# Hybrid decoder step: plain transposes of the chunk outputs, the inverse row sums moved to the output block, and six of 64 groups of value pages weighed by VectorE

## The chip, the cores and the metric

The kernel runs on one core of a Trainium2 chip. The metric is the time of one execution on the device, in microseconds; lower is better. A page of the profile shows one execution, with the engines named PE (TensorE), DVE (VectorE), ACT (ScalarE), POOL (GpSimd) and SP (SyncE, which issues most of the transfers).

## The reference, cut to what matters

```python
def fox_prompt(q, k, v, logf):          # 8 heads of 64, SEQ = 2048, causal
    s = einsum('bqhd,bkhd->bhqk', qi, k) * scale + cq[..., None] - ck[..., None, :]
    p = softmax(where(mask, s, -inf))
    return einsum('bhqk,bkhd->bqhd', p, v)

def fox_sample(q, k_new, v_new, logf_new, k_past, v_past, logf_past):
    # 8 sequences, each with 32 pages of 128 past rows, gathered through a page table
    ...
    o = einsum('bhqk,bkhd->bqhd', p, v_all)

def mem_attention(q_m, mem_k, mem_v):   # 4 heads of 64 over 256 memory tokens
    ...

def mix_out(y_conv, y_fox, y_mem, out_norm_g, w_out):
    y = concat([_normalize(y_conv), _normalize(y_fox), _normalize(y_mem)])
    return (y * out_norm_g) @ w_out
```

Around this lie an input projection ahead and a SwiGLU block behind; both are untouched in what they compute. All of it is float32.

## The kernel before, in words

The program is a row of stages with a barrier between them: `project_all`, `attend`, `combine`, `gate_up`, `down`. The change touches `attend` and `combine`.

`attend` is laid out in slots, 373 of them. Each engine walks through the same slots in the same order, with its own part of each, and its queue is in order. A head of the prompt attention is 40 slots (units of 128 keys by up to 512 queries, in four chunks of 512 queries), a memory head 8. For one unit PE transposes four 128x128 blocks of the probabilities into a PSUM bank (L1425), ACT copies the bank as the high half (L1486), DVE subtracts it for the low half (L1599), and three slots later PE multiplies both by the stacked values (L1414, L1415). There are three such banks, `ps_turned`, in rotation. When a chunk is complete, ACT copies its output (64 rows of the high values and 64 rows of the low ones, by 512 queries) to `o_t`, and two slots after the end PE brings it back to token rows and adds the two halves in one go, by a matmul with `fold`, two identities on top of each other (L1441). DVE takes the reciprocal of the row sums (L1605) and multiplies by it as it empties the bank (L1610). There are 48 chunks: 12 heads by four.

Beside this, POOL weighs the value pages of the eight sample sequences: 64 groups of four pages. Of each group it multiplies 128x2048 values by their probabilities (L1334), adds the two halves of the group (L1343), and adds the result to the sequence's sum (L1347; for the first group of a sequence the one addition L1341). SP issues the four transfers of group g at slot `page_slot(g)`, one group every 5.5 slots, and waits there until group g-3, whose buffer it is, has been added:

```python
def page_slot(g):
    return 0 if g < 3 else int((g - 3) * PACE) + SECOND_PAGES
```

Two of four convolution tiles are computed by POOL ahead of group 63, and two behind it. The store of the last one stands in SP's queue ahead of the load of the memory part of the first tile `y_first`, whose squares, root and normalisation end the stage.

`combine` walks over 16 tiles of 128 tokens and a tile of the samples. For a tile, ACT takes the sums of squares of the three groups (`square`), POOL the root (`root`, L1877, L1880), DVE normalises (`normalise`, L2001), PE transposes (L2135), and 48 matmuls with `w_out` follow; DVE adds the residual (L2015) and scales the turned rows (L2025). From tile 4 on POOL computes the convolution too (`conv`, L1863 to L1872), directly behind the root of the tile before.

## Time and profile before

| | |
|---|---|
| median of 3 runs | 2729.73 us |
| lowest and highest | 2722.56 and 2731.79 us |
| the profiled execution, first to last instruction | 2721.6 us |

No time beyond the span is given for the profiled execution itself; the nearest of the runs is 1 us above the span and the median 8 us above it. To read the rows below: a row of the view by groups gives the count, the busy time and the mean of one instruction, and behind the bar the idle time of the engine just before them. A row of the timeline gives start, duration, engine, line and tiles.

### The profile page before, as it was taken

Reading aid. Unit: us, or ns where it says so; the run is one execution under the profiler, and the core shown is the slowest. Engines: PE = TensorE matmul, PEld = TensorE weight load, DVE = VectorE, ACT = ScalarE, POOL = GpSimd, SP = SyncE. Lnnn points to the kernel's source line nnn. Section 1 sums busy time; section 2 is a strip of 40 time slices with the busy share of each in tenths; the row PEclk is TensorE's granted clock in tenths of the full one; section 3 lists DMA queues with packets and bytes.
Section 4 is the critical chain, followed back from the end, with each engine's and each line's share of the span. In section 5 each row is a group of like instructions: output and inputs, shape, how many; then the busy total and the mean of one; then the engine's idle time right before and its main releaser. Section 6 shows DMA issues by size and latency. Waiting matters only on the chain. (4 is left out here: it accounts for less than half of the span.)

```text
span 2721.6 us, 42356 instructions
## 1 busy us (share of the span) xinstructions
PE 2611.8 (96%) x14722; PEld 2358.1 (87%) x14722; DVE 1950.3 (72%) x2561; ACT 1168.6 (43%) x2053; POOL 1733.3 (64%) x1004
## 2 busy tenths in 40 slices
PE   8999999889999998899999999999999999999998
PEld 7999899877777777777799998999999997888887
DVE  5366687588888888666587888787887784454564
ACT  4222321377777778533353334333433332232343
POOL 3487688489999999565656776677656660222232
PEclk9999999999999999999999999999999999999999
DMA  6587899666667676775635343534345536755564
GB/s 207 176 258 251 272 295 308 174 175 177 174 187 192 181 191 185 232 247 188 201 105 174 115 132 114 174 114 132 115 117 152 157 104 202 245 171 179 182 227 139
DMA packets 470965, 498.20 MB, mean 183 GB/s; under 512 B 172171, under 2 KB 359558, under 8 KB 469722
## 3 DMA queue, kind: packets, MB, share of 16 engines
q1 hardware_dynamic: 449970, 470.00, 57.5%
q10 hardware_dynamic: 20496, 24.45, 2.6%
q8 instruction: 118, 1.93, 0.3%
q0 software_dynamic: 288, 1.05, 0.1%
q14 instruction: 93, 0.76, 0.1%
HBM read 398.11 MB, written 94.16 MB: 181 GB/s over the span
## 5 line engine op out<-in xcount | busy, mean ns | idle before, releaser
L2792 PE MATMUL ps_gate_up<-h_hi,w_hi 128*128 128x344 f32 (+1 forms) x1584 | 510.3, 322 | 12.3 <-DVE h_lo L2658 12.1
L2793 PE MATMUL ps_gate_up<-h_lo,w_hi 128*128 128x344 f32 (+1 forms) x1584 | 508.2, 321 | 0.0
L2794 PE MATMUL ps_gate_up<-h_hi,w_lo 128*128 128x344 f32 (+1 forms) x1584 | 507.3, 320 | 0.0
L2792 PEld LDWEIGHTS ps_gate_up<-h_hi,w_hi 128*128 128x128 f32 x1584 | 299.8, 189 | 15.1 <-DVE h_lo L2658 14.0
L2794 PEld LDWEIGHTS ps_gate_up<-h_hi,w_lo 128*128 128x128 f32 x1584 | 300.3, 190 | 0.0
L2793 PEld LDWEIGHTS ps_gate_up<-h_lo,w_hi 128*128 128x128 f32 x1584 | 300.1, 189 | 0.0
L881 PE MATMUL ps_proj<-w_hi,h_lo 128*128 128x428 f32 (+1 forms) x800 | 283.3, 354 | 0.0
L1599 DVE TENSOR_TENSOR split_halves<-ps_turned,split_halves 128x512 fp32r<-128x512 f32 (+1 forms) x352 | 210.5, 614 | 63.0 <-ACT split_halves L1486 60.5
L2986 POOL TENSOR_TENSOR stock<-common 128x512 f32<-128x512 f32 x55 | 87.0, 1593 | 261.1 <-DMA common<-in_w_down 260.9
L2517 POOL TENSOR_TENSOR stock<-common 128x512 f32<-128x512 f32 x64 | 103.5, 1616 | 232.3 <-DVE w_lo L2643 232.3
L3188 PE MATMUL ps_down<-wd_hi,split_halves 128*128 128x512 f32 x616 | 241.4, 392 | 6.0 <-DVE wd_lo L3096 5.9
L3190 PE MATMUL ps_down<-wd_hi,act_lo 128*128 128x512 f32 x616 | 240.7, 391 | 0.0
L3189 PE MATMUL ps_down<-wd_lo,split_halves 128*128 128x512 f32 x616 | 240.7, 391 | 0.0
L1486 ACT ACTIVATE split_halves<-ps_turned 128x512 fp32r<-128x512 f32 (+1 forms) x352 | 185.9, 539 | 108.9 <-PE ps_turned L1425 94.6
L3034 ACT ACTIVATE split_halves<-stock 128x768 fp32r<-128x768 f32 (+2 forms) x114 | 83.3, 776 | 302.4 <-PE ps_down L3190 288.5
L1425 PE MATMUL ps_turned<-ident,probs 128*128 128x128 f32 x1216 | 194.1, 277 | 15.9 <-DVE split_halves L1599 10.1
L3112 DVE TENSOR_TENSOR acc<-acc,ps_down 128x512 f32<-128x512 f32 x96 | 62.3, 683 | 202.9 <-PE ps_down L3190 202.9
L1425 PEld LDWEIGHTS ps_turned<-ident,probs 128*128 128x128 f32 x1216 | 144.0, 140 | 59.4 <-DVE split_halves L1599 22.6
L2643 DVE TENSOR_TENSOR w_lo<-stock,w_hi 128x2048 fp32r<-128x2048 f32 x64 | 159.6, 2494 | 25.4 <-ACT w_hi L2566 25.4
L528 POOL TENSOR_TENSOR stock<-stock,q_row 128x2048 f32<-128x2048 f32 x32 | 158.6, 4961 | 24.8 <-DMA stock<-in_cache_k 24.8
L730 DVE TENSOR_REDUCE part_scores<-stock 128x32 f32<-128x2048 f32 x48 | 109.4, 2284 | 89.0 <-POOL stock L528 88.5
L1334 POOL TENSOR_TENSOR common<-common,lead 128x2048 f32<-128x2048 f32 x43 | 156.1, 3631 | 19.2 <-DMA common<-in_cache_v 19.2
(396 smaller groups left out, 7326.9 us busy)
## 6 DMA issues: line engine op xcount, KB each, us to landing
stock<-in_cache_k SPq DMA_DIRECT2D x192, 256.0 KB, 3.4
common<-in_cache_v SPq DMA_DIRECT2D x172, 256.0 KB, 3.1
stock<-act_combined SPq DMA_DIRECT2D x56, 704.0 KB, 4.2
common<-in_w_gate SPq DMA_DIRECT2D x33, 1024.0 KB, 5.4
common<-in_w_up SPq DMA_DIRECT2D x33, 1024.0 KB, 5.9
common<-in_w_down SPq DMA_DIRECT2D x44, 512.0 KB, 5.9
page_v<-in_cache_v SPq DMA_DIRECT2D x84, 256.0 KB, 3.0
common<-in_w_in SPq DMA_DIRECT2D x44, 428.0 KB, 4.7
```

The costliest lines, as they stand in the source:

```text
L528: pool.tensor_tensor(part, part, query, ALU.mult).then_inc(s.pool_done, 1)
L881: mm = pe.matmul(ps[:, bank, 0:w], a_lo, w_hi[:, d, :], start=False, stop=(j == 3 and d == 1))
L1425: turned = pe.transpose(out[:, r * P:(r + 1) * P], probs(u.head, QCH * u.ch + r, u.j * P, (u.j + 1) * P), c.ident[:])
L1486: act.activation(a.p_hi[:, m % PARTS, r0 * P:], ps_t[:, bank_of["unit", m], r0 * P:], ACT.Copy).then_inc(s.t_hi, 1)
L1599: dve.tensor_tensor(a.p_lo[:, m % PARTS, r0 * P:], ps_t[:, bank_of["unit", m], r0 * P:], a.p_hi[:, m % PARTS, r0 * P:].bitcast(F32), ALU.s ...
L2643: dve.tensor_tensor(shape(w_lo[g % 2][:, 0:4]), shape(combos_second if g == 1 else combo), shape(w_hi[g % 2][:, 0:4]).bitcast(F32), ALU.su ...
L2792: pe.matmul(acc, a_hi, h_hi[:, d, :], start=d == 0, stop=False)
L2793: pe.matmul(acc, a_hi, h_lo[:, d, :], start=False, stop=False)
L2794: mm = pe.matmul(acc, a_lo, h_hi[:, d, :], start=False, stop=d == H - 1)
L3188: pe.matmul(out, a_hi[:, n % 2, j, :], w_hi[:, slot, :], start=first, stop=False)
L3189: pe.matmul(out, a_hi[:, n % 2, j, :], w_lo[:, slot, :], start=False, stop=False)
L3190: mm = pe.matmul(out, a_lo[:, n % 2, j, :], w_hi[:, slot, :], start=False, stop=end)
```

## The change

It does four things.

1. Chunk outputs are brought back by four plain transposes with `ident` (out 128x512, high and low halves side by side) in place of four matmuls with `fold`, and DVE adds the halves as it empties the bank, by a `tensor_reduce` over a pair of elements that lie 64 apart.
2. The row sums are kept for all 12 heads (`inverse`), and DVE takes one reciprocal for each head. The rows of y are multiplied by the inverses later: the first tile by DVE at the end of `attend` (`first_scaled`, in two parts), tiles 1 to 15 by POOL in `combine` (`scale_heads`, 128x768), ahead of the sums of squares.
3. Of the groups 9, 17, 25, 33, 41 and 49, DVE weighs the pages, one page of 128x512 in each of the slots `page_slot(g)` + 8 to + 11, and POOL waits for all four before it adds.
4. Some small tiles are moved onto others to make room (`low`, `first_low`, `sums`, `small`, `wide`).

```diff
+    by_vector = range(9, 50, 8)
+    weigh_at = {page_slot(g) + 8 + j: (g, j) for g in by_vector for j in range(4)}
...
-                    pool.tensor_tensor(part..., part..., weights.unsqueeze(3).to_broadcast([P, 4, FH, HD]), ALU.mult).then_inc(s.weighed, 1)
-                    pool.wait_ge(s.weighed, g + 1)
+                    if g in by_vector:
+                        pool.wait_ge(s.page_weighed, 4 * (by_vector.index(g) + 1))
+                    else:
+                        pool.tensor_tensor(...).then_inc(s.weighed, 1)
+                        weighed += 1
+                        pool.wait_ge(s.weighed, weighed)
...
                         for r in range(QCH):
-                            mm = pe.matmul(out[:, r * HD:(r + 1) * HD], a.o_t[:, k % 2, r * P:(r + 1) * P], c.fold[:], start=True, stop=True)
-                        mm.then_inc(s.o_ready, 1)
+                            turned = pe.transpose(out[:, r * P:(r + 1) * P], a.o_t[:, k % 2, r * P:(r + 1) * P], c.ident[:])
+                        turned.then_inc(s.o_ready, 1)
...
-                                       accum_out=a.sums[:, parity, i:i + 1]).then_inc(s.probs, 1)
+                                       accum_out=a.inverse[:, piece.head, i:i + 1]).then_inc(s.probs, 1)
...
+                    if n in weigh_at:
+                        g, j = weigh_at[n]
+                        page = a.page_v[g % 3][:, j].rearrange("p (h d) -> p h d", d=HD)
+                        at = (4 * g + j) * FH
+                        if j == 0:
+                            dve.wait_ge(page_in[g % 3], 64 * (g // 3 + 1))
+                        dve.tensor_tensor(page, page, dec.scores[:, at:at + FH].unsqueeze(2).to_broadcast([P, FH, HD]), ALU.mult).then_inc(s.page_weighed, 1)
                     u = ended_at(n - 2)
                     if u:
-                        dve.reciprocal(a.inv[:, part], a.sums[:, parity, part]).then_inc(s.inverted, 1)
-                        dve.wait_ge(s.inverted, k + 1)
+                        halves = ps_t[:, bank_of["fold", k], :].rearrange("p (r s d) -> p r d s", r=QCH, s=2)
                         dve.wait_ge(s.o_ready, k + 1)
...
-                        dve.tensor_tensor(a.o_out[:, u.ch, :, :], ps_t[...], a.inv[:, part].unsqueeze(2).to_broadcast([P, QCH, HD]), ALU.mult).then_inc(s.o_out, 1)
+                        dve.tensor_reduce(a.o_out[:, u.ch, :, :], halves, AX.X, ALU.add).then_inc(s.o_out, 1)
+                        if u.ch == NT // QCH - 1:
+                            dve.wait_ge(s.probs, exp_index[u.head, NT - 1] + 1)
+                            dve.reciprocal(a.inverse[:, u.head, :], a.inverse[:, u.head, :]).then_inc(s.inverted, 1)
...
+                dve.wait_ge(s.mem_ahead, 16)
+                dve.wait_ge(s.inverted, FH + MH)
+                first_scaled(FH, FH + MH)
...
+                def scale_heads(k):
+                    own = y[k % 3][:, CW:].rearrange("p (h d) -> p h d", d=HD)
+                    pool.wait_ge(y_in[k % 3], y_landed(k))
+                    pool.tensor_tensor(own, own, c.inverse[:, :, k:k + 1].to_broadcast([P, FH + MH, HD]), ALU.mult).then_inc(s.y_scaled, 1)
...
+                scale_heads(1)
                 for k in range(N):
                     if k:
                         root(k)
+                    if 1 < k + 1 < NT:
+                        scale_heads(k + 1)
                     if CONVS <= k + 1 < NT:
                         conv(k + 1)
...
-                        act.wait_ge(y_in[k % 3], y_landed(k))
+                        act.wait_ge(s.y_scaled, k)
```

The order of the instructions on DVE around group 49, which is the last of the six, in the seventh head (in the program's order; `common` is the page buffer, `lead` holds the probabilities, `split_halves` the low halves of a unit). Before:

```order
L1591 TENSOR_TENSOR v_stacked<-stock,v_stacked 128x16x64
L1599 TENSOR_TENSOR split_halves<-ps_turned,split_halves 128x512
L1605 RECIPROCAL inverse<-row_sums 128x4
L1610 TENSOR_TENSOR o_out<-ps_turned,inverse 128x256
L1564 ISA probs,low<-ps_scores,stock 128x384
L1564 ISA low 128x1
L1599 TENSOR_TENSOR split_halves<-ps_turned,split_halves 128x512
L1564 ISA probs,low<-ps_scores,stock 128x512
L1564 ISA low 128x1
L1599 TENSOR_TENSOR split_halves<-ps_turned,split_halves 128x512 x2
```

The same place on DVE, now:

```order
L1608 TENSOR_TENSOR split_halves<-ps_turned,split_halves 128x512
L1616 TENSOR_TENSOR common<-common,lead 128x512
L1624 TENSOR_REDUCE o_out<-ps_turned 128x256
L1568 ISA probs<-ps_scores,stock 128x384
L1568 ISA probs 128x1
L1608 TENSOR_TENSOR split_halves<-ps_turned,split_halves 128x512
L1616 TENSOR_TENSOR common<-common,lead 128x512
L1568 ISA probs<-ps_scores,stock 128x512
L1568 ISA probs 128x1
L1608 TENSOR_TENSOR split_halves<-ps_turned,split_halves 128x512
L1616 TENSOR_TENSOR common<-common,lead 128x512
L1608 TENSOR_TENSOR split_halves<-ps_turned,split_halves 128x512
L1616 TENSOR_TENSOR common<-common,lead 128x512
```

Four multiplications with both inputs in SBUF stand between the units' subtractions now, and the last of them is behind the fourth subtraction.

On POOL, groups 48 and 49 and the start of group 50 before:

```order
L1334 TENSOR_TENSOR common<-common,lead 128x2048
L1341 TENSOR_TENSOR stock<-common 128x1024
L1334 TENSOR_TENSOR common<-common,lead 128x2048
L1343 TENSOR_TENSOR common<-common 128x1024
L1347 TENSOR_TENSOR stock<-stock,common 128x1024
```

and now:

```order
L1337 TENSOR_TENSOR common<-common,lead 128x2048
L1345 TENSOR_TENSOR stock<-common 128x1024
L1347 TENSOR_TENSOR common<-common 128x1024
L1351 TENSOR_TENSOR stock<-stock,common 128x1024
```

The second multiplication is gone, and the addition behind it waits for DVE.

In `combine`, POOL's order in the round of tile 3, before:

```order
L1880 TENSOR_TENSOR rstd<-rstd,minus_half 128x3
L1863 TENSOR_TENSOR stock<-conv_c_h 128x768
L1865 TENSOR_TENSOR stock<-stock 128x768
L1867 TENSOR_TENSOR conv_sum<-stock 128x256
L1869 TENSOR_TENSOR conv_sum<-conv_sum,stock 128x256
```

and now:

```order
L1912 TENSOR_TENSOR rstd<-rstd,minus_half 128x3
L1904 TENSOR_TENSOR y<-y,inverse_sums 128x768
L1889 TENSOR_TENSOR stock<-conv_c_h 128x768
L1891 TENSOR_TENSOR stock<-stock 128x768
L1893 TENSOR_TENSOR conv_sum<-stock 128x256
L1895 TENSOR_TENSOR conv_sum<-conv_sum,stock 128x256
```

The multiplication by the inverses has come between the root and the convolution.

## Rows read from the trace of the kernel before

**Rows 1.** The page's first part: busy time of each engine and its share of the span.

```profile
PE 2611.8 (96%) x14722; PEld 2358.1 (87%) x14722; DVE 1950.3 (72%) x2561; ACT 1168.6 (43%) x2053; POOL 1733.3 (64%) x1004
```

**Rows 2.** Windows in attend: stretch, length, busy time of PE, PEld, DVE, ACT, POOL.

```profile
588.00:1028.00 440.00, 413.12 (x2607) 343.56 (x2607) 382.37 (x751) 334.93 (x624) 430.22 (x155) 1.00 0.69 184
1028.00:1117.00 89.00, 79.24 (x567) 68.43 (x565) 68.72 (x112) 70.82 (x213) 86.49 (x44) 1.00 0.69 189
```

**Rows 3.** Waits of POOL from 588 to 1117: total, times, longest.

```profile
POOL page_v L1334 <- DMA page_v<-in_cache_v: 2.3, 1, 2.3
```

**Rows 4.** Timeline of attend's end: PE, POOL and SP.

```profile
1114.96 1.10 PE L1441 MATMUL ps_turned<-fold,stock 128*128 128x64 f32 x8
...
1116.51 0.72 POOL L1319 TENSOR_TENSOR page_v<-page_v 128x256 f32<-128x256 f32 x1
...
1117.63 0.43 SPq L1283 DMA_DIRECT2D lead<-mem  x1
```

**Rows 5.** Groups by line and form, 540 to 1125.

```profile
L1599 DVE TENSOR_TENSOR split_halves<-ps_turned,split_halves 128x512 fp32r<-128x512 f32 x256 | 173.4, 687 | 40.1 <-ACT split_halves L1486 37.8
L1334 POOL TENSOR_TENSOR common<-common,lead 128x2048 f32<-128x2048 f32 x43 | 156.1, 3631 | 19.2 <-DMA common<-in_cache_v 19.2
...
L1591 DVE TENSOR_TENSOR v_stacked<-stock,v_stacked 128x1024 fp32r<-128x1024 f32 x8 | 23.4, 2921 | 0.6 <-ACT v_stacked L1514 0.6
L1610 DVE TENSOR_TENSOR o_out<-ps_turned,inverse 128x256 f32<-128x256 f32 x48 | 20.4, 424 | 10.6 <-DVE inverse L1605 5.0 <-issue 4.3
L1552 DVE TENSOR_REDUCE low<-ps_scores 128x4 f32<-128x1024 f32 x16 | 19.4, 1214 | 0.2 <-PE ps_scores L1400 0.2
```

**Rows 6.** Timeline of PE's weight loads around one chunk output.

```profile
701.42 1.08 PEld L1441 LDWEIGHTS ps_turned<-fold,stock 128*128 128x128 f32 x8
...
702.43 0.19 PEld L1414 LDWEIGHTS ps_out<-split_halves,v_stacked 128*128 128x128 f32 x1
...
702.77 0.59 PEld L1425 LDWEIGHTS ps_turned<-ident,probs 128*128 128x128 f32 x4
...
703.33 0.19 PEld L1399 LDWEIGHTS ps_scores<-k_stacked,q_hi 128*128 128x128 f32 x1
```

**Rows 7.** Timeline of DVE and POOL around one split of the values.

```profile
904.21 3.62 POOL L1334 TENSOR_TENSOR common<-common,lead 128x2048 f32<-128x2048 f32 x1
...
904.41 4.51 DVE L1591 TENSOR_TENSOR v_stacked<-stock,v_stacked 128x1024 fp32r<-128x1024 f32 x1
...
907.91 3.24 POOL L1343 TENSOR_TENSOR common<-common 128x1024 f32<-128x1024 f32 x1
```

**Rows 8.** Timeline of POOL and DVE around group 49.

```profile
963.68 3.63 POOL L1334 TENSOR_TENSOR common<-common,lead 128x2048 f32<-128x2048 f32 x1
...
967.38 3.26 POOL L1343 TENSOR_TENSOR common<-common 128x1024 f32<-128x1024 f32 x1
...
968.31 0.68 DVE L1599 TENSOR_TENSOR split_halves<-ps_turned,split_halves 128x512 fp32r<-128x512 f32 x1
...
971.13 1.28 DVE L1599 TENSOR_TENSOR split_halves<-ps_turned,split_halves 128x512 fp32r<-128x512 f32 x2
```

**Rows 9.** Groups by line and form in combine, 1122 to 1350.

```profile
L1991 DVE TENSOR_TENSOR wo_lo<-common,wo_hi 128x1024 fp32r<-128x1024 f32 x6 | 7.1, 1222 | 1.8 <-ACT wo_hi L1928 1.8
...
L2041 DVE TENSOR_REDUCE sums<-lead 128x64 f32<-128x2048 f32 x1 | 4.1, 4123 | 0.0
```

**Rows 10.** Timeline of combine, one tile: POOL and DVE.

```profile
1193.86 1.84 POOL L1863 TENSOR_TENSOR stock<-stock 128x768 f32<-128x768 f32 x1
1193.93 5.17 DVE L2001 SCALAR_TENSOR_TENSOR y_normed<-lead,rstd,gain_out 128x256 f32<-128x256 f32 x3 [2.26 <-POOL rstd L1880]
...
1197.76 1.06 POOL L1867 TENSOR_TENSOR conv_sum<-stock 128x256 f32<-128x256 f32 x1
```

**Rows 11.** Waits of PE from 1150 to 1340: total, times, longest.

```profile
PE ps_turned L2135 <- DVE h_turned L2025: 3.8, 5, 1.5
```

**Rows 12.** Timeline of ACT at the start of combine: the first sum of squares.

```profile
1130.42 0.42 ACT L1940 ACTIVATE squares<-y 128x256 f32<-128x256 f32 x1 [1.68 <-DMA y<-mem]
```

More of the change, by code:

```diff
@@ L128, in finish_constants @@
     dve.tensor_copy(c.causal_r[:], causal[:])
-    dve.tensor_copy(c.fold[0:HD, :], c.ident[0:HD, 0:HD])
-    dve.tensor_copy(c.fold[HD:P, :], c.ident[HD:P, HD:P])
     for k in range(P // PAGES):
@@ L1333, in _ @@
                         pool.wait_ge(s.raised, 4)
-                    pool.tensor_tensor(part.rearrange("p a (h d) -> p a h d", d=HD), part.rearrange("p a (h d) -> p a h d", d=HD),
-                                       weights.unsqueeze(3).to_broadcast([P, 4, FH, HD]), ALU.mult).then_inc(s.weighed, 1)
-                    pool.wait_ge(s.weighed, g + 1)
+                    if g in by_vector:
+                        pool.wait_ge(s.page_weighed, 4 * (by_vector.index(g) + 1))
+                    else:
+                        pool.tensor_tensor(part.rearrange("p a (h d) -> p a h d", d=HD), part.rearrange("p a (h d) -> p a h d", d=HD),
+                                           weights.unsqueeze(3).to_broadcast([P, 4, FH, HD]), ALU.mult).then_inc(s.weighed, 1)
+                        weighed += 1
+                        pool.wait_ge(s.weighed, weighed)
                     if g % PGROUPS == 0:
@@ L1525, in _ @@
                         act.wait_ge(s.conved, 1)
-                        act.wait_ge(s.fox_ahead, 16)
+                        act.wait_ge(s.first_scaled, 1)
                         for m in range(2):
@@ L1565, in lows, with first_scaled @@
                                              a.neg_cum[:, piece.p0:piece.p1], -1.0, start, ALU.add, ALU.min, low).then_inc(s.min, 1)
+                def first_scaled(h0, h1):
+                    own = y_first[:, CW + h0 * HD:CW + h1 * HD].rearrange("p (h d) -> p h d", d=HD)
+                    dve.tensor_tensor(own, own, a.inverse[:, h0:h1, 0:1].to_broadcast([P, h1 - h0, HD]), ALU.mult).then_inc(s.first_scaled, 1)
                 dve.memset(a.q_lo[HD:P, :].bitcast(F32), 0.0).then_inc(s.low_zeroed, 1)
@@ L1600, in _ @@
                                           ALU.subtract).then_inc(s.t_lo, 1)
+                    if n in weigh_at:
[5 more added lines that the diff above has]
+                        dve.tensor_tensor(page, page, dec.scores[:, at:at + FH].unsqueeze(2).to_broadcast([P, FH, HD]), ALU.mult).then_inc(s.page_weighed, 1)
                     u = ended_at(n - 2)
                     if u:
-                        k, parity = chunk_index[u.head, u.ch], u.head % 2
-                        part = slice(QCH * u.ch, QCH * u.ch + QCH)
-                        dve.reciprocal(a.inv[:, part], a.sums[:, parity, part]).then_inc(s.inverted, 1)
-                        dve.wait_ge(s.inverted, k + 1)
+                        k = chunk_index[u.head, u.ch]
+                        halves = ps_t[:, bank_of["fold", k], :].rearrange("p (r s d) -> p r d s", r=QCH, s=2)
                         dve.wait_ge(s.o_ready, k + 1)
@@ L1609, in _ @@
                             dve.wait_ge(stored[u.ch], 16 * u.head)
-                        dve.tensor_tensor(a.o_out[:, u.ch, :, :], ps_t[:, bank_of["fold", k], 0:QCH * HD].rearrange("p (r d) -> p r d", d=HD),
-                                          a.inv[:, part].unsqueeze(2).to_broadcast([P, QCH, HD]), ALU.mult).then_inc(s.o_out, 1)
+                        dve.tensor_reduce(a.o_out[:, u.ch, :, :], halves, AX.X, ALU.add).then_inc(s.o_out, 1)
+                        if u.ch == NT // QCH - 1:
+                            dve.wait_ge(s.probs, exp_index[u.head, NT - 1] + 1)
+                            dve.reciprocal(a.inverse[:, u.head, :], a.inverse[:, u.head, :]).then_inc(s.inverted, 1)
+                    if n == last_chunk + 4:
+                        dve.wait_ge(s.fox_ahead, 16)
+                        dve.wait_ge(s.inverted, FH)
+                        first_scaled(0, FH)
+                dve.wait_ge(s.mem_ahead, 16)
+                dve.wait_ge(s.inverted, FH + MH)
+                first_scaled(FH, FH + MH)
                 dve.wait_ge(s.gain_ahead, 16)
@@ L1690, in combine @@
         ss, rstd = sb("sum_squares", [P, N, 3]), sb("rstd", [P, N, 3])
-        sm, ones_8 = sb("sums", [P, NS + NM]), sb("ones_8", [P, DB])
-        small, wide = sb("small", [P, 2, FH]), sb("wide", [P, DB, FH])
+        listed, at = c.pages[:].bitcast(F32), 0
+        sm, at = listed[:, at:at + NS + NM], at + NS + NM
+        ones_8, at = listed[:, at:at + DB], at + DB
+        small, at = listed[:, at:at + 2 * FH].rearrange("p (a h) -> p a h", a=2), at + 2 * FH
+        wide = listed[:, at:at + DB * FH].rearrange("p (b h) -> p b h", b=DB)
         h_out = sb("h_turned", [P, 2, DT, P])
@@ L1696, in combine @@
         names = ("w_in0 w_in1 w_in2 w_in3 w_hi w_lo gains conv_w_in conv_in0 conv_in1 y_in0 y_in1 y_in2 x_in0 x_in1 x_in2 st0 st1 st2 "
-                 "conv conv_step squared var rstd normed turned y_hi y_lo made res "
+                 "conv conv_step y_scaled squared var rstd normed turned y_hi y_lo made res "
                  "ahead h_st0 h_st1 gain_t_in x_squared x_var x_rstd x_normed h_turned h_made s_in v_in own_step state_done zeroed picked summed all_sum inverted m_made masked added link s_conv s_row last_done s_stored tokens_in tok_step t_step lead_hi lead_lo")
@@ L3231, in decoder_step @@
                   page_before=y_first[:, 0:P], seq_of_page=early_sb("seq_of_page", [P, 2, DB]),
-                  fold=early_sb("fold", [P, HD]), ones=early_sb("ones", [P, 1]),
-                  pages=early_sb("pages", [1, DB * PAGES], I32), page_index=early_sb("page_index", [P, 2], U32),
+                  inverse=early_sb("inverse_sums", [P, FH + MH, NT]), ones=early_sb("ones", [P, 1]),
+                  pages=early_sb("pages", [P, DB * PAGES], I32), page_index=early_sb("page_index", [P, 2], U32),
                   gathered=whole.enter_context(nc.semaphore("gathered")), kept=whole.enter_context(nc.semaphore("kept")),
```

13 lines of the change are left out of this document (7 added, 6 removed).

## The prediction, made before the changed kernel was run

> **What bounds the kernel now.** I read the page first, then windows, then waits, then the timeline of the stage's end. The page's shares mislead here: over the whole span PE is busy 96% and POOL 64% [rows 1]. In `attend` it is otherwise. From 588 to 1117 us POOL is busy 430.22 + 86.49 = 516.7 of 529 us (98%), PE 492.4 (93%), DVE 451.1 (85%; 382.37 of 440, 87%, up to 1028) [rows 2]. POOL's longest wait for data in that stretch is 2.3 us [rows 3]: it is one unbroken chain of page groups and convolution tiles. The end of the stage hangs on it. PE's last chunk output is done at 1114.96 + 1.10 = 1116.06, and POOL's last convolution step at 1116.51 + 0.72 = 1117.23; SP, whose queue waits for that step, issues the load of the memory rows only then, at 1117.63 [rows 4], and squares, root and normalisation follow. So the stage has two near bounds, PE at 1116.1 and POOL at 1117.2, and POOL is the one that releases the end.
>
> **The change part by part.** The sum is made against the profiled execution, 2721.6 us.
>
> *Chunk outputs on PE.* With `fold`, eight weight loads and matmuls take from 701.42 to the next load at 702.43, 1.01 us; four transposes of the same shape as the new ones take 702.77 to 703.33, 0.56 us [rows 6]. That is 0.45 us for each, 48 x 0.45 = 21.6 us of PE. Alone it gives nothing, since POOL's chain ends the stage. It moves the slots earlier, by at most 27 x 0.45 = 12.2 us at group 49, because 27 of the 48 outputs stand ahead of it.
>
> *Emptying the bank on DVE.* L1610 takes 0.424 us for 256 elements [rows 5]. The reduction reads 512. Read at the rate of L1599 (512 from PSUM, 0.687 us) or of L1552 (1024 in 1.214) it takes 0.6 to 0.69 [rows 5]; the other bound is a reduction whose elements lie apart, 4.12 us for 2048 [rows 9], so 1.03 for 512, though that one reads SBUF. I take 0.69, nearest in memory and size: +0.26 each, against a reciprocal in each chunk and 5.0 us of waits behind it [rows 5] that go. Upper end +0.6 each. The Trainium skill (Vector Engine (DVE) Microarchitecture Reference, section 5.2) gives 1.73 ns a column for a source that hops every element against 1.054, so by it 0.89 us here; no row shows it for PSUM.
>
> *Weighing on DVE.* POOL is rid of 6 x 3.63 = 21.8 us [rows 5]. DVE gets 24 multiplications of 128x512 with both inputs in SBUF. L1991 does 1024 such elements in 1.22 us [rows 9]; I take 0.69 each, as L1599. The same form beside a busy POOL costs more: the eight L1591 average 2.92 against 1.22, a mean wait of 1.7 us [rows 5, 9]. One of them, started at 904.41, ends at 908.9, 1.1 us behind the POOL multiplication of 904.21 to 907.83, about its own length, and the POOL addition that follows is stretched to 3.24 us [rows 7]. So such an instruction waits for the POOL instruction in progress and then holds up the next. The Trainium skill (SBUF — State Buffer, "Who interferes with whom") has this as an exclusive lock: a VectorE instruction with two SBUF inputs and a GpSimd one that reads SBUF exclude each other for a whole instruction. By that rule the worst wait is a whole 3.63 us, by the rows 1.7 on average; the trace agrees with the rule. What it speaks against is this very move.
>
> *The wait that POOL gets.* This decides. POOL reached group 49 at 963.68 and began its addition at 967.38. DVE's subtractions in the four slots of the weighings ran from 968.31 to 971.13 + 1.28 = 972.41 [rows 8], all later. In the new order the fourth weighing stands behind the fourth subtraction, so with nothing else moved DVE is done at 972.41 + 4 x 0.69 = 975.2, and POOL's addition starts 7.8 us later than before, where it should start 3.6 earlier. Queued behind it are all of POOL's groups 49 to 63, two convolution tiles and the stage's end: 1117.23 - 967.38 = 149.9 us of unbroken work that nothing shortens. The end of POOL therefore moves by what the start of this addition moves. The five earlier vector groups don't add to that; each only lets POOL wait for the slots again.
> How much earlier do the slots come? 12.2 us at most. DVE's extra work ahead of group 49 is 20 x 0.69 = 13.8, and where POOL is busy a wait of 1.7: I count one in each of four bursts, 6.8. Four such instructions in four slots exceed DVE's 13% of idle time; of the 20.6 us I let two thirds vanish in idle time and in the slots' lead, and a third, 7 us, delay the slots. That leaves 5 us (an estimate; bounds 0 and 12.2). At group 49 itself one more wait, 1.7. So POOL's end moves by 7.8 + 1.7 - 5 = +4.5 us. Bounds: 7.8 - 12.2 = -4.4 with no contention and all of PE's gain; 7.8 + 4 x 1.7 = +14.6 with every weighing held up and no gain. The pages themselves are not late: they are issued at the group's slot, eight slots ahead.
>
> *The tail of attend.* DVE's multiplication of the memory rows, 128x256, comes between load and squares: half of 0.69 and a hand-over, +0.5.
>
> *combine.* `scale_heads(1)`, 128x768 on POOL, by L1334's rate 3.63 x 768/2048 = 1.4 us, stands ahead of the first sum of squares, which began as soon as its rows landed [rows 12]; ACT's splits of `w_out` queue behind it. +1, bounds 0 and 1.4. For later tiles POOL's 1.4 us come directly ahead of `conv`, when DVE normalises, again two SBUF inputs. Now the three parts take 5.17 us, ending just behind POOL's third instruction (1197.76 + 1.06) [rows 10]. With the scaling first, the third is the 768-wide product: 1.4 + 1.84 + about 2.1 and a part of DVE, 5.9 to 6. That is +0.8 a tile. In five tiles PE waits for what DVE does next, the turned rows [rows 11], so 5 x 0.8 = 4; in the others PE's matmuls hide it. Bounds 0, and 12 x 0.8 = 10. The removed copies to `fold` (two, at the start) and the tiles laid over others I cost at nothing: they lie beside other work of `project_all`.
>
> **Sum.** 4.5 + 0.5 + 1 + 4 = +10 us: 2731.6 against the profile's 2721.6. The median of the runs shown is 8 us above the profile, so I forecast 2729.7 + 10 = 2740 us.
>
> **The rivals.** About 0.3%, 8 us, is what a measurement of this kernel can tell from no change.
> - *The slots come early in full* (0.25). PE is busy 93% and may pass on all of its 0.45 us; POOL, standing idle at a vector group, holds up no weighing. POOL's end: -4.4; tail and combine 0.5 + 1 + 2: total about -1, 2729. For it: PE's high share. Against it: DVE at 87% has little to give.
> - *POOL never waits: faster* (0.1). If DVE's weighings were done before POOL asks, POOL's end moves by -21.8 and PE's by -21.6, and with +5.5 for the rest the kernel takes 2729.7 - 16 = 2713. It decides when the slots stand 7.8 + 3.6 = 11.4 us earlier against POOL than now at group 49. PE's gain of 12.2 would just reach that, but only if no weighing cost a slot anything, and POOL, saving 3.6 a group, moves forward too. Group 49's rows speak against it.
> - *DVE becomes the bound: much slower* (0.18). All 24 weighings wait 1.7: 24 x 2.4 = 57 us on an engine that has 13% idle, 529 - 451 = 78 us from 588 on, and the reductions at +0.6 make 29 more. Then the slots come no earlier, POOL's end moves by +14.6, combine by up to 6: about +21, 2751.
> - My forecast, POOL kept waiting by DVE's late place with part of PE's gain lost: 0.47.
>
> **How the numbers follow.** The range is 2723 to 2755: below, most of the first rival (-1 and some 6 us under it); above, the third at +21 and the upper bounds of combine with it. Outside I leave the second rival and the far end of the third. Slower by over 8 us: the forecast's larger part (0.34; its terms reach down to +4) and most of the third (0.17), 0.51. Faster: the second and a little of the first, 0.11. Within: 0.38.
>
> **What would show it.** The spacing of the transposes of a chunk output, 0.56 us; the reduction's mean, 0.6 to 0.7 or 1.0; the weighings' mean, 0.7 where POOL stands still and above 2 where it works; POOL waiting for DVE at its additions of the six groups, longest at group 9 and a few us at each later one, with the addition of group 49 starting at about 972; PE idle for 15 us or more ahead of the end of attend, since it is done before POOL; in combine normalisations of about 6 us and PE waiting about 1.5 us at L2135 where it waited 0.7. The forecast is wrong if POOL's addition of group 49 starts before 967, or if PE still ends within 2 us of POOL, which would mean that DVE held it all along.

## The result: slower by 1%

| | before | after |
|---|---|---|
| median of the runs (4 and 4) | 2726.17 us | 2752.76 us |
| lowest to highest | 2722.56 to 2731.79 | 2748.74 to 2762.53 |
| ratio, 95% interval | | 1.0102 [1.0085, 1.0120] |
| first to last instruction of the profiled execution | 2721.6 us | 2753.2 us |

The change costs 26.6 us, where 10 were forecast. The direction was right and 2752.76 lies in the range of 2723 to 2755, but the size was more than twice the forecast. (The profiles differ by 31.6 us, since that of the kernel before shows one of its fastest executions.) Between the two profiled executions the first matmul of each stage stands 3.5 us later at the start of `attend`, 22.4 at the first product of `combine` and 31.6 at the start of `gate_up`, and behind that nothing is added. So `attend` costs 18.8 us, `combine` 9.2; nothing ties the 3.5 ahead of both to the change (last section).

The page's busy row and the windows of `attend` after, which answer to [rows 1, 2]:

```profile
PE 2603.9 (95%) x14530; PEld 2340.5 (85%) x14530; DVE 1985.6 (72%) x2549; ACT 1168.7 (42%) x2053; POOL 1734.6 (63%) x1013
```

```profile
588.00:1028.00 440.00, 397.56 (x2417) 323.02 (x2417) 392.00 (x738) 327.08 (x608) 389.19 (x142) 0.99 0.65 177
1028.00:1117.00 89.00, 76.99 (x527) 65.43 (x526) 73.91 (x106) 72.05 (x209) 86.96 (x39) 0.98 0.74 199
```

POOL, 98% busy before, has 389 of 440 us: its chain is broken. DVE has gone from 382 to 392. The waits of POOL from 588 to 1150 (total, times, longest), where the wait of [rows 3] is 2.3 us:

```profile
POOL common L1347 <- DVE common L1616: 26.9, 4, 12.5
POOL page_v L1347 <- DVE page_v L1616: 14.9, 2, 7.5
```

POOL is rid of six multiplications, 21.8 us, and stands 41.8 us waiting for their substitutes. Group 49 on POOL and on DVE, which answer to [rows 8]:

```profile
979.59 2.38 POOL L1345 TENSOR_TENSOR stock<-common 128x1024 f32<-128x1024 f32 x1
989.68 2.38 POOL L1347 TENSOR_TENSOR common<-common 128x1024 f32<-128x1024 f32 x1 [7.71 <-DVE common L1616]
```

```profile
983.57 0.67 DVE L1616 TENSOR_TENSOR common<-common,lead 128x512 f32<-128x512 f32 x1
...
985.85 0.67 DVE L1616 TENSOR_TENSOR common<-common,lead 128x512 f32<-128x512 f32 x1
...
987.66 0.68 DVE L1616 TENSOR_TENSOR common<-common,lead 128x512 f32<-128x512 f32 x1
...
988.86 0.68 DVE L1616 TENSOR_TENSOR common<-common,lead 128x512 f32<-128x512 f32 x1
```

The addition starts at 989.68 instead of 967.38, 22.3 us later, and POOL's last convolution step ends 21.6 us later. The end of `attend` on PE, POOL and SP, which answers to [rows 4]:

```profile
1134.53 0.66 PE L1445 MATMUL ps_turned<-ident,stock 128*128 128x128 f32 x4
```

```profile
1138.10 0.72 POOL L1319 TENSOR_TENSOR page_v<-page_v 128x256 f32<-128x256 f32 x1
```

```profile
1139.23 0.43 SPq L1283 DMA_DIRECT2D lead<-mem  x1
```

PE is done at 1135.19, POOL at 1138.82: the gap has grown from 1.2 to 3.6 us only. PE, with 21 us less to do, ends 19 us later than before, 3.5 of them from ahead of the stage. The groups of DVE from 588 to 1117 and PE's weight loads around one chunk output answer to [rows 5, 6]:

```profile
L1608 DVE TENSOR_TENSOR split_halves<-ps_turned,split_halves 128x512 fp32r<-128x512 f32 x236 | 159.1, 683 | 35.2 <-ACT split_halves L1490 33.3
...
L1624 DVE TENSOR_REDUCE o_out<-ps_turned 128x256 f32<-128x512 f32 x40 | 27.2, 680 | 1.2 <-PE ps_turned L1445 1.1
...
L1616 DVE TENSOR_TENSOR common<-common,lead 128x512 f32<-128x512 f32 x16 | 12.6, 789 | 0.0
```

```profile
690.01 0.59 PEld L1445 LDWEIGHTS ps_turned<-ident,stock 128*128 128x128 f32 x4
690.56 0.19 PEld L1418 LDWEIGHTS ps_out<-split_halves,v_stacked 128*128 128x128 f32 x1
```

So the prices were right: transposes 0.55 us, the reduction 0.68, a weighing 0.68 in 21 of 24 cases. In `combine`, DVE and POOL in one tile, PE's waits at the turning of the rows and the first sum of squares answer to [rows 10 to 12]:

```profile
1221.52 5.95 DVE L2036 SCALAR_TENSOR_TENSOR y_normed<-lead,rstd,gain_out 128x256 f32<-128x256 f32 x3 [2.26 <-POOL rstd L1912]
```

```profile
1221.45 1.50 POOL L1904 TENSOR_TENSOR y<-y,inverse_sums 128x768 f32<-128x768 f32 x1
1222.91 2.02 POOL L1889 TENSOR_TENSOR stock<-stock 128x768 f32<-128x768 f32 x1
1225.01 2.17 POOL L1891 TENSOR_TENSOR stock<-stock 128x768 f32<-128x768 f32 x1
```

```profile
PE ps_turned L2170 <- DVE h_turned L2060: 10.5, 7, 3.0
```

```profile
1154.32 0.42 ACT L1975 ACTIVATE squares<-y 128x256 f32<-128x256 f32 x1 [3.22 <-POOL y L1904]
```

The normalisation takes 5.95 us and ends just behind POOL's third instruction, as worked out.

### The profile page after: what moved, and what is told of

Read it like the earlier page. It is cut to its first block and busy times, and to the rows that moved or that the text cites. A ratio compares the mean times of both kernels' runs of the same rounds, so it can differ in the third digit from the quotient of the medians.

```text
span 2753.2 us, 41973 instructions
## 1 busy us (share of the span) xinstructions
PE 2603.9 (95%) x14530; PEld 2340.5 (85%) x14530; DVE 1985.6 (72%) x2549; ACT 1168.7 (42%) x2053; POOL 1734.6 (63%) x1013
## 5 line engine op out<-in xcount | busy, mean ns | idle before, releaser
L1403 PE MATMUL ps_scores<-k_stacked,q_hi 128*128 128x512 f32 (+3 forms) x384 | 148.9, 393 | 19.0 <-DVE q_lo L1587 9.3
```

## The experiments

All times are set against the kernel before, run on the same chip. The table's other columns are from each kernel's profiled execution, in us against the same event of the kernel before, and the first four count from the first score matmul of `attend`, so that what happened ahead of the stage is out of them. The columns of POOL give the end of the addition of a group's two halves. (At group 49 its start moves by 0.9 us more than its end, 18.8 in the changed kernel, since the addition of [rows 8] took 3.26 us and takes 2.38 now.) "Slot" is DVE's subtraction of the fifth unit of the seventh head, "PE" the last product with the values. Two pairs share one `attend` (the changed kernel and "scaling behind", the two without weighings); they differ by 5 and 3 us in it, and by 6 and 3 in the slot. A smaller difference in a single column tells nothing.

| kernel | median, before: ratio [interval] | POOL adds group 9 | group 49 | slot | PE | attend | combine |
|---|---|---|---|---|---|---|---|
| changed | 2752.8, 2726.2: 1.0102 [1.0085, 1.0120] | +8.9 | +17.9 | +10.2 | +15.4 | +18.8 | +9.2 |
| no weighing on DVE | 2734.7, 2723.8: 1.0034 [1.0019, 1.0050] | -1.3 | -2.8 | -9.0 | -6.0 | -1.7 | +7.7 |
| weighing alone | 2746.7, 2723.8: 1.0066 [1.0041, 1.0091] | +9.1 | +19.1 | +10.7 | +14.4 | +18.8 | +0.1 |
| 4 slots earlier | 2752.0, 2723.8: 1.0085 [1.0060, 1.0110] | +6.3 | +11.5 | +9.3 | +13.2 | +14.6 | +9.7 |
| scaling behind | 2745.8, 2723.8: 1.0073 [1.0049, 1.0097] | +5.5 | +12.8 | +4.4 | +10.4 | +13.7 | +1.7 |
| narrow weighing | 2747.7, 2729.0: 1.0070 [1.0048, 1.0093] | +5.7 | +4.2 | -2.3 | +0.1 | +5.4 | +9.6 |
| behind, no weighing | 2730.0, 2729.0: 1.0003 [0.9989, 1.0017] | -0.2 | +0.4 | -5.9 | -2.9 | +1.4 | +1.9 |
| nobody weighs six | 2730.2, 2729.0: 1.0008 [0.9993, 1.0023] | -5.5 | -11.7 | -7.1 | -10.2 | -8.3 | +7.7 |
| two groups, slot + 4 | 2735.2, 2729.0: 1.0021 [1.0007, 1.0036] | -3.3 | -3.1 | -9.2 | +1.6 | +0.5 | +0.6 |
| 24 more subtractions | 2741.2, 2725.5: 1.0056 [1.0038, 1.0074] | -1.4 | -1.7 | -0.4 | +0.7 | +0.5 | +9.3 |
| two groups, slot + 6 | 2731.9, 2725.5: 1.0019 [1.0008, 1.0029] | -3.1 | -1.1 | -7.2 | -2.1 | -0.7 | +1.8 |
| row sums later | 2754.3, 2725.5: 1.0093 [1.0077, 1.0109] | +4.9 | +13.3 | +6.6 | +10.8 | +14.5 | +9.4 |
| group 9 alone | 2744.7, 2726.4: 1.0078 [1.0062, 1.0094] | +6.6 | +5.2 | -0.9 | +2.7 | +6.1 | +8.2 |

**1. The two halves of the change.** Without the weighings on VectorE:

```diff
-    by_vector = range(9, 50, 8)
+    by_vector = range(0)
```

> The change without its weighings on VectorE (all 64 groups weighed by GpSimd); transposes, reductions, late inverse and the scaling in combine stay. Theory A (the six bursts cost attend its time, through DVE's late place and through slots that DVE delays): attend ends within 2 us of before, because POOL's chain is as long as before, though the slots run 0.4 to 1.8 us a head earlier than before; combine keeps its cost of about 9 us; in all before + 8 to + 12, so 15 to 20 us under the changed kernel. Rival B (reductions or transposes slow the slots by themselves): slots later than before by several us at group 49 and attend longer by 5 us or more. Rival C (combine's +9 is an after-effect of a late start): combine costs nothing here and the kernel is level with before.

The kernel before, with the weighings only (the lines of the change that belong to `by_vector`, `weigh_at` and `page_weighed`, put into it):

> The kernel before with only the weighing of six groups by VectorE added; products with the fold matrix, inverse in attend and combine as before. Theory A: attend grows by as much as in the changed kernel or more, 18 to 25 us, since DVE's extra work is there and PE has no gain to give back, with POOL's addition of group 49 about 21 us later than before; combine costs nothing; in all before + 18 to + 25. Rival D (the weighings cost only in company with the reductions): attend + 5 or less. If combine also grows by some us here, its cost is no matter of the scaling.

Both came as theory A has it. The transposes alone bring the slots 9.0 us forward at the seventh head (24 chunk outputs of 0.45 us stand ahead, 10.8 us) and the last product 6.0, and `attend` gets 1.7 of it, because POOL's chain ends the stage. The weighings alone cost `attend` 18.8 us and `combine` nothing. Whether PE's gain gives anything back once DVE's work holds the slots, these runs don't tell. By the medians the two together cost 10.9 + 22.8 = 33.7 us where the changed kernel costs 26.6; by the ratios they make 1.0100 where it has 1.0102, and `attend` costs 18.8 us with and without the transposes.

TensorE's clock is no rival for the cause. Its mean granted clock over `attend` was 0.98 before, 0.96 in the changed kernel and 0.97 with no weighing on DVE, and the last of these has an `attend` no longer than before.

**2. Place or load.** First, the same work four slots earlier:

```diff
-    weigh_at = {page_slot(g) + 8 + j: (g, j) for g in by_vector for j in range(4)}
+    weigh_at = {page_slot(g) + 4 + j: (g, j) for g in by_vector for j in range(4)}
```

> The changed kernel with each weighing four slots earlier (slot + 4 + j instead of + 8 + j); DVE does the same work. Theory A has two parts. By the late place alone, POOL's waits of 42 us in six groups mostly vanish (under 10 us) and attend ends 10 to 20 us earlier than in the changed kernel, PE then being the engine that ends last. By DVE's load alone, the slots' delays are the same as in the changed kernel, the additions of POOL wait less, but attend ends less than 5 us earlier because PE's own last chunk output comes no earlier.

POOL's addition of group 49 came 6.4 us less late, but its waits in the six groups are still 35.9 us (41.8 in the changed kernel), the slots are as late (+ 9.3 against + 10.2) and the time is the same within the intervals. That is the outcome named for the load. POOL simply arrives earlier and waits again. Then the load was all but taken away and the place kept:

```diff
-                        dve.tensor_tensor(page, page, dec.scores[:, at:at + FH]..., ALU.mult).then_inc(s.page_weighed, 1)
+                        dve.tensor_tensor(page[:, 0:1], page[:, 0:1], dec.scores[:, at:at + 1]..., ALU.mult).then_inc(s.page_weighed, 1)
```

> The changed kernel with each of the 24 weighings on VectorE cut to 64 of its 512 elements, in the same slots; it leaves out the other seven eighths of the weighing of these six groups. POOL still waits for them, but DVE has almost nothing to do. If the late place costs (theory A as forecast): slots run early as without weighings (by 8 us at head 5), POOL's addition of group 49 comes 7.8 - 8 = about 0 us later than before, attend within 3 us of before, so about before + 8 with combine. If DVE's work is what costs (theory F: DVE has no idle time in the slots, each weighing delays every later slot by its 0.6 us): the whole + 19 of attend goes, and even turns into a gain of 0 to 6 us, since PE and POOL both end earlier. If the waits themselves cost (theory G: a semaphore wait in DVE's queue for the pages): attend stays at + 10 or more.

Here theory F fell: `attend` costs 5.4 us, 7.1 more than with no weighing on DVE, though of the 24 weighings 20 now take 0.21 or 0.22 us. (The other four take 1.7 to 2.1, held up by POOL; all 24 together 11.7 us, where the four kernels with six full groups and the new outputs have 21 to 26.) The late place alone costs, but more than the 3 us expected of it, because the slots came only 2.3 us early and not 8 (item 4). Then the load was kept and the wait taken away, in the kernel with no weighing on DVE:

```diff
+    twice_at = sorted(page_slot(g) + 8 + j for g in range(9, 50, 8) for j in range(4))
...
+                        if n in twice_at:
+                            dve.tensor_tensor(a.p_lo[...], ps_t[...], a.p_hi[...].bitcast(F32), ALU.subtract).then_inc(s.page_weighed, 1)
+                            dve.wait_ge(s.page_weighed, twice_at.index(n) + 1)
```

> The changed kernel without weighings on VectorE, but with DVE's subtraction of the probabilities done twice in the 24 slots in which the weighings stood (0.69 us each, once more into the same place, with a wait for the first). DVE gets the same load in the same slots as in the changed kernel, but POOL waits for nothing of it and is spared nothing. Theory F (DVE's time goes into the slots in full): at group 49 the slots stand 20 x 0.7 = 14 us later than in the run with no weighing on VectorE, that is 5 to 7 us later than before the change; PE's last chunk output + 8 to + 10, attend + 5 to + 12, in all before + 13 to + 20. If DVE's idle time takes the load up (my forecast's two thirds): slots 5 us later than without it, attend within 2 us of before, in all before + 10.

Of some 12 us of extra work ahead of the slot, 8.6 pass into it (-9.0 becomes -0.4; 5.5 against the other kernel with no weighing, at -5.9), most of it within the bursts and none given back between them. The time is 4.8 us longer by the medians (15.7 against 10.9 above before, with intervals that overlap), but `attend` grows by only 2.2 us against its base: POOL doesn't wait for DVE, and PE's last chunk output, which ended 5.2 us ahead of POOL's last convolution step, now ends 0.2 ahead of it. So theory F was half right for the slots and wrong for `attend` (+ 0.5, where it had + 5 to + 12), though the median lies in its range of + 13 to + 20. A delay of the slots costs little as long as PE ends ahead of POOL and POOL doesn't wait for DVE.

**3. One late group.** The sharpest test of the place, with a sixth of the load:

```diff
-    by_vector = range(9, 50, 8)
+    by_vector = (9,)
```

> The changed kernel with only group 9 weighed by VectorE (in the same slots + 8 + j), the other 63 by GpSimd. DVE's extra work is a sixth. By the place (one late group sets POOL's unbroken chain back, and nothing behind it is shorter): POOL's addition of group 9 starts 9 to 10 us later against the stage's start than with no weighing on VectorE, and so does every later addition, up to group 49; attend + 7 to + 9 and, with 8 of combine, the whole + 15 to + 18, though only 4 of the 24 weighings are left. By the load (each weighing delays the slots): a sixth of the cost of the six, attend + 2 or 3 against the kernel without weighings on VectorE, before + 12 to + 14, and POOL's additions are back in place within a few groups.

The timeline of POOL at group 9, the wait of PE's weight loads for the row sums from 588 to 1140 (total, times, longest), and the two waits of PE at which the slots fall back:

```profile
621.92 2.46 POOL L1345 TENSOR_TENSOR stock<-page_v 128x1024 f32<-128x1024 f32 x1
636.82 2.40 POOL L1347 TENSOR_TENSOR common<-common 128x1024 f32<-128x1024 f32 x1 [12.44 <-DVE common L1616]
```

```profile
PEld ps_turned L1450 <- POOL stock L1355: 11.8, 5, 5.5
```

```profile
695.12 1.86 PE L1450 MATMUL ps_turned<-stock,ones 128*1 128x512 f32 x2 [2.12 <-POOL stock L1355]
...
899.49 1.86 PE L1450 MATMUL ps_turned<-stock,ones 128*1 128x512 f32 x2 [5.32 <-POOL stock L1355]
```

One wait of 12.4 us, less the 3.6 of the multiplication, should set POOL's addition back by 8.8 us; it is 7.9 (-1.3 without it, + 6.6 with it), and 40 groups later it still stands 8.0 us later (-2.8 and + 5.2). `attend` costs 7.8 us more than without the group, as the place has it and not the load: 4 of the 24 weighings make up 7.4 of the 15.7 us by which the medians of the changed kernel and of the first experiment differ against before (18.3 and 26.6 against 10.9), and by the ratios 0.44 of 0.68%. And something more is seen: the slots, which DVE's 2.7 us can delay by no more than that, stand 8.1 us later than without the group. Against that kernel they fall back mostly in two steps, 3.5 us at about 695 and 3.7 at about 900, just where PE waits 2.1 and 5.3 us for POOL's row sums (0 and 1.7 without the group). So POOL's lateness comes back to PE.

**4. How the lateness comes back.** In the narrow run, PE and its clock after one such wait (the windows' columns are length, busy PE, PEld, DVE, ACT and POOL, granted clock, DMA share, GB/s), and DVE and POOL at the first weighing behind it:

```profile
690.14 1.02 PE L1450 MATMUL ps_turned<-stock,ones 128*1 128x512 f32 x2 [2.13 <-POOL stock L1355]
```

```profile
688.00:692.00 4.00, 1.87 (x6) 0.70 (x6) 0.62 (x2) 0.79 (x4) 3.92 (x3) 0.91 1.24 240
692.00:696.00 4.00, 4.00 (x19) 3.49 (x18) 2.29 (x2) 1.47 (x3) 3.92 (x2) 0.67 1.24 250
```

```profile
694.32 1.89 DVE L1616 TENSOR_TENSOR page_v<-page_v,lead 128x64 f32<-128x64 f32 x1
```

```profile
693.75 2.38 POOL L1345 TENSOR_TENSOR stock<-common 128x1024 f32<-128x1024 f32 x1
```

PE waits 2.1 us, works at a mean of 0.67 of its clock in the next four microseconds (part of them at the level of 1.2 GHz), and a weighing of 64 elements takes 1.89 us because it ends only with POOL's addition, at 696.1. At this place the slots lose some 4.5 us. So the row sums were moved back in the changed kernel:

```diff
-        return [b for b in range(DB) if min(page_slot(PGROUPS * b + PGROUPS - 1) + 18, SLOTS_ALL - 2) == n]
+        return [b for b in range(DB) if min(page_slot(PGROUPS * b + PGROUPS - 1) + 24, SLOTS_ALL - 2) == n]
```

> The changed kernel with the transposes of each row's page sum on PE six slots later (24 behind the load of its last group instead of 18). PE waited 6.8 us for POOL there in the changed kernel, 0 before. Theory I (POOL, late from its waits for DVE, holds up PE, which closes a ring: PE late, DVE late, POOL late again): these waits go, slots at head 5 and later come 4 to 7 us earlier, attend and the whole 4 to 7 us shorter than the changed kernel. If DVE alone sets the slots: within 2 us of the changed kernel.

PE's waits for the row sums went, and the time stayed. At the very same place now DVE, POOL and PE show this:

```profile
695.98 3.90 DVE L1616 TENSOR_TENSOR page_v<-page_v,lead 128x512 f32<-128x512 f32 x1
```

```profile
695.71 3.62 POOL L1337 TENSOR_TENSOR common<-common,lead 128x2048 f32<-128x2048 f32 x1
```

```profile
701.17 0.47 PE L1403 MATMUL ps_scores<-k_stacked,q_hi 128*128 128x512 f32 x1 [3.27 <-DVE probs L1568]
```

With PE not held up, the weighing meets POOL at its multiplication and lasts until 0.6 us behind its end, and PE waits 3.3 us for DVE. Theory I's single path fell; there are two, and one takes the other's place.

**5. What the move could give, and other places for it.** The weighing of the six groups left out on both engines:

```diff
-                    if g in by_vector:
-                        pool.wait_ge(s.page_weighed, 4 * (by_vector.index(g) + 1))
-                    else:
+                    if g not in by_vector:
...
-                    if n in weigh_at:
+                    if False:
```

> The changed kernel with the weighing of the six groups left out on both engines (their pages are summed without weights). It bounds what the move could give. Theory F: slots come early in full, 1.3 us a head, PE's last chunk output 6 us before where it was; POOL, 21.8 us shorter, ends with PE; attend 6 to 9 us shorter than before, combine still + 8 or 9, in all within 3 us of before. If PE and not DVE held the slots in the changed kernel: attend stays within 3 us of before or longer.

If nobody does the work, `attend` gains 8.3 us, which `combine` takes back: level with before. With the scaling of item 6 as well, some 6 us would be left of it (an estimate: -8.3 + 1.7; not run), and that is about the most that moving these six groups could give. Then two groups only, where DVE had idle time, with the scaling of item 6:

```diff
-    by_vector = range(9, 50, 8)
-    weigh_at = {page_slot(g) + 8 + j: (g, j) for g in by_vector for j in range(4)}
+    by_vector = (25, 54)
+    weigh_at = {page_slot(g) + 4 + j: (g, j) for g in by_vector for j in range(4)}
```

> The changed kernel with two groups weighed by VectorE instead of six (25 and 54, whose weighings now stand in positions 12 to 15 and 11 to 14 of a head, where DVE had 2 us of idle time in eight slots), each four slots earlier, and the scaling in combine behind convolution and root. Theory F: the slots lose at most 2 us, POOL's end moves by - 7 and PE's by - 4 to - 6; attend - 4 to - 6, combine + 2; 2 to 5 us under before. If weighings cost wherever they stand (a wait for POOL's instruction in progress): attend 0 or longer, level with before or slower.

Group 54 on DVE, POOL and PE, and all eight weighings from 588 to 1117:

```profile
997.68 1.73 DVE L1616 TENSOR_TENSOR common<-common,lead 128x512 f32<-128x512 f32 x1 [4.07 <-DMA common<-in_cache_v]
999.34 0.68 DVE L1608 TENSOR_TENSOR split_halves<-ps_turned,split_halves 128x512 fp32r<-128x512 f32 x1
999.94 3.50 DVE L1616 TENSOR_TENSOR common<-common,lead 128x512 f32<-128x512 f32 x1
```

```profile
998.82 4.06 POOL L1337 TENSOR_TENSOR page_v<-page_v,lead 128x2048 f32<-128x2048 f32 x1
```

```profile
1004.72 0.76 PE L1403 MATMUL ps_scores<-k_stacked,q_hi 128*128 128x512 f32 x1 [8.12 <-DVE probs L1568]
```

```profile
L1616 DVE TENSOR_TENSOR common<-common,lead 128x512 f32<-128x512 f32 x8 | 14.2, 1774 | 4.1 <-DMA common<-in_cache_v 4.1
```

With POOL in step, its pages reach their buffer only shortly before it wants them, since there are three buffers: DVE waits 4.1 us for the transfer and then meets POOL at work (1.77 us a weighing against 0.68). PE stands still for 8.1 us, and 10 us of slots are lost in one burst. The kernel is 0.2% above before, where theory F had it 2 to 5 us under. Two slots later:

```diff
-    weigh_at = {page_slot(g) + 4 + j: (g, j) for g in by_vector for j in range(4)}
+    weigh_at = {page_slot(g) + 6 + j: (g, j) for g in by_vector for j in range(4)}
```

> Two groups on VectorE (25 and 54) as in the run before, scaling in combine behind, but each weighing six slots behind the group's page load instead of four. Theory H (at four slots the pages have not landed and POOL is still at work on the group ahead, so DVE waits for DMA 4 us and is shut out by POOL for up to 3 us): the DMA wait of DVE goes, the weighings' mean falls from 1.8 to about 1 us, and the kernel is 3 to 7 us faster than with four slots, so within 3 us of before. If DVE's 8 instructions cost as much wherever they stand: before + 5 or more as with four slots.

```profile
L1616 DVE TENSOR_TENSOR common<-common,lead 128x512 f32<-128x512 f32 x8 | 9.3, 1163 | 0.0
```

The wait for the transfer has gone and the mean is 1.16 us, as theory H has it, but not its gain of 3 to 7 us: the kernel is still 0.2% above before and not distinguishable from the run at four slots. So early costs a wait for POOL's instruction, late costs POOL's chain, and at none of the places tried (4 and 8 slots behind the load for six groups, 4 and 6 for two) does the move pay. The Trainium skill (SBUF — State Buffer, "Who interferes with whom") states that a VectorE instruction with two SBUF inputs and a GpSimd instruction that reads SBUF shut each other out for a whole instruction. The rows at 694.32, 695.98 and 999.94 agree: each ends 0.1 to 0.6 us behind POOL's instruction.

**6. The scaling in combine.** Behind the convolution and the root instead of ahead:

```diff
-                    if 1 < k + 1 < NT:
-                        scale_heads(k + 1)
                     if CONVS <= k + 1 < NT:
                         conv(k + 1)
...
                     if k >= 2:
                         x_root(k - 2)
+                    if 1 < k + 1 < NT:
+                        scale_heads(k + 1)
```

> The changed kernel with the scaling of head rows in combine issued on POOL behind the convolution and the root of the x rows instead of ahead of them; the same instructions. If the place of the scaling costs (POOL late with the products that DVE's normalisation excludes, PE waiting for the turned rows): combine falls from + 9 to + 3 or less and the kernel runs 5 to 8 us under the changed kernel. If its mere work costs, or its wait for the rows from memory: within 2 us of the changed kernel, or slower, since the squares of ACT now wait for a later scaling. Attend is as in the changed kernel.

The same tile as above on DVE, and PE's waits from 1145 to 1390:

```profile
1214.76 5.18 DVE L2036 SCALAR_TENSOR_TENSOR y_normed<-lead,rstd,gain_out 128x256 f32<-128x256 f32 x3 [2.25 <-POOL rstd L1912]
```

```profile
PE ps_turned L2170 <- DVE h_turned L2060: 5.6, 7, 1.5
```

5.95 us are 5.18 again, PE waits 5.6 instead of 10.5, and `combine` costs 1.7 instead of 9.2, with the same instructions: 7.5 of 9.2 us were the place. Together with no weighing on DVE:

> The changed kernel without weighings on VectorE and with the scaling in combine behind convolution and root. Theory F and the place of the scaling together: attend - 1.7 as in the run without weighings, combine + 1.7 as in the run with the scaling moved back; level with before within 3 us. If the two costs are not additive: combine + 5 or more.

Level with before: 1.1 us above it, where the same kernel with the scaling ahead is 10.9 above. It is the best of the versions that compute the whole result, and it is no faster than the kernel before: PE's 21 us go unused while POOL ends the stage.

## Why the prediction was wrong

- *What bounds the stage, chunk outputs, reduction, weighing without a lock*: right. 0.55, 0.68 and 0.68 us against 0.56, 0.69 and 0.69. The reduction over elements 64 apart in PSUM takes as long as the subtraction of 512 adjacent ones (0.68 us), not the 0.89 estimated from the Trainium skill (Vector Engine (DVE) Microarchitecture Reference, section 5.2), whose 1.73 ns stands there for a source that hops 4 KiB with every element.
- *The place term, +7.8 at group 49*: right within 1.5 us. It is a term of the addition's start, which lies 0.9 us above the table's column of ends: in the changed kernel 7.8 + 10.2 = 18.0, measured 18.8; with the scaling behind 7.8 + 4.4 = 12.2, measured 13.7; narrow, where the four weighings took 2.4 us (one of them held up for 1.6) and not 2.8, and with the slots 2.3 us early, 7.4 - 2.3 = 5.1, measured 5.1.
- *One wait for POOL at group 49, +1.7*: wrong, 0. POOL stands while DVE weighs, and the four weighings of group 49 took 0.67 or 0.68 us; three of 24 were held up at all.
- *The slots come 5 us earlier*: this is the step that failed. They came 4.4 to 10.2 us later in the four kernels with six weighed groups and the new outputs. PE's gain was 9.0 of the 10.8 us possible at that unit (5.9 in the second kernel with the same `attend`); DVE's load cost 8.6 (5.5) where 7 were counted; and 6.7 to 8.1 us (3.6 to 5.0 against that second kernel) were not in the sum at all: the lateness of POOL that comes back by the row sums, by PE's clock and by the locks (narrow, and group 9 alone). "The five earlier vector groups don't add to that; each only lets POOL wait for the slots again" overlooked it: they don't add on POOL, but each makes the slots later for which POOL waits next, a ring that I had cut open at group 49. Its two routes are shown; how much each carries is not. At group 49 the addition started 18.8 us late where 4.5 were forecast, and of the 14.3 between them this step is 15.2 (from 5 early to 10.2 late), the place + 0.8 and the wait - 1.7.
- *The tail, +0.5*: from POOL's last convolution step to the first product of `combine`, 8.2 us have become 9.0.
- *combine, +5*: mechanism right, size short. +9.2; PE's waits at the turned rows grew by 5.9 us (4.6 to 10.5), where 4 were counted, and the first sum of squares began 1.5 us later behind the stage's first product, where 1 was counted: it waited 3.2 us for a scaling that itself took 2.6 beside DVE (1.5 where POOL came first, as at 1221.45). The rest, 1.8 us, was not traced.
- *Among the rivals*, the third (DVE as the bound) named nearly the right size, +21, by the wrong road: it has all weighings waiting for POOL. That 2752.76 lies in the range is owed to this rival's bound, and so is luck. The sign that DVE held the slots, PE ending close to POOL, is there (3.6 us), if not below the 2 us that I had set.

## What to carry to other kernels

Before work is moved off an engine whose chain is unbroken, ask at which moment the substitute is ready against the moment at which the chain arrives: one wait of 12 us was never made up in 54 groups, and cost about as much as the five behind it. Where several engines wait for each other in a ring of slots, a delay must not be followed on one engine only: here each engine handed it on, and the idle time behind it gave nothing back. An instruction that lies ahead of a known collision and needn't is better put behind it: the same scaling cost 9.2 or 1.7 us by its place alone.

## What the runs showed of the hardware that was not expected

Who comes first in one meeting of DVE and POOL, decided by some 0.1 us, goes with 4 us of the start of `attend`, with or without this change. In `project_all`, DVE and POOL of the kernel before:

```profile
415.75 0.43 DVE L735 SCALAR_TENSOR_TENSOR lead<-part_scores,lead 128x256 f32<-128x256 f32 x1
```

```profile
416.46 4.62 POOL L528 TENSOR_TENSOR key_pages<-key_pages,q_row 128x2048 f32<-128x2048 f32 x1 [1.06 <-DMA key_pages<-in_cache_k]
```

and of the changed kernel, where the page landed earlier against DVE:

```profile
413.89 4.77 DVE L733 SCALAR_TENSOR_TENSOR lead<-part_scores,lead 128x256 f32<-128x256 f32 x1
```

```profile
413.76 4.62 POOL L526 TENSOR_TENSOR key_pages<-key_pages,q_row 128x2048 f32<-128x2048 f32 x1 [0.21 <-issue]
```

DVE, 0.13 us behind POOL instead of 0.7 ahead of it, takes 4.77 us for 0.43 us of work. SP waits 6.6 us for DVE instead of 1.9 before it issues the next page loads, PE waits 4.4 us at about 440, and `attend` starts 3.5 us later. Of the 14 profiled executions, one of each kernel, DVE came first in six (by 0.02 to 0.7 us), and `attend` started 0.0 to 5.0 us later than in the kernel before, 2.0 on average. POOL came first in eight (by 0.07 to 0.4 us), with 3.5 to 7.5 us, 5.9 on average. The two groups overlap, so it isn't all of the shift, and that the meeting causes its part was not tried. Kernels with weighings stand on both sides, and the kernel with none and the scaling behind was the latest of all, so nothing ties the shift to the change. It may be a part of the spread of some 10 us between executions of one kernel.
